# Seven-product blocks: VectorE's order changed, and two sums of weight quarters moved from GpSimd to VectorE

### What does this kernel compute?

```python
def squared_relu_mlp(x, w1, w2):
    return jnp.square(jax.nn.relu(x @ w1)) @ w2

# in each of the two layers, after the mixer
x = layer_norm(DEEPNORM_ALPHA * x + squared_relu_mlp(x, mlp_w1[layer], mlp_w2[layer]), ln2_g[layer], ln2_b[layer])
```

### Which lines change?

GpSimd no longer makes the two sums of weight quarters at the head of a block. VectorE makes them, between `low(0)` and `low(1)`. In VectorE's order the packing of the sample rows moves ahead of `operand(3)`; `low(3)` moves ahead of `total(2)`; the first bank of product 2 is taken in ahead of `total(3)` and the other three right behind it, ahead of `low(4)` and `operand(6)`; the four banks of product 3 are taken in ahead of `total(4)`; `operand(7)` and `operand(8)` move behind `low(5)` and `low(6)`; and the taking in of product 5 is cut into two pairs around `operand(9)`. The other engines' code is as before.

```diff
@@ -654,14 +654,8 @@
                 for j in range(4):
                     fill_low(z_slot(j), j % 2, Z_FILLS * l + j + 1)
                 with pool.Fori(0, N_Z) as i:
-                    f, a = 11 * i + (Z_FILLS * l + 4), 2 * i + 2 * N_Z * l
-
-                    pool.wait_ge(z_in[0], 32 * i + 16 * (14 * l + 3))
-                    pool.wait_ge(z_in[2], 32 * i + 16 * (12 * l + 1))
-                    pool.tensor_tensor(RAW[:, 2, :], RAW[:, 2, :], RAW[:, 0, :], ALU.subtract).then_inc(z_add, 1)
-                    pool.wait_ge(z_add, a + 1)
-                    pool.wait_ge(z_in[3], 32 * i + 16 * (12 * l + 1))
-                    pool.tensor_tensor(RAW[:, 4, :], RAW[:, 3, :], RAW[:, 2, :], ALU.subtract).then_inc(z_add, 1)
+                    f = 11 * i + (Z_FILLS * l + 4)
+
                     fill_low(z_slot(0), 0, f + 1)
                     fill_low(z_slot(1), 1, f + 2)
                     for n, (j, r) in enumerate(((2, 1), (3, 2), (0, 3), (1, 0), (2, 4), (3, 1), (0, 2), (1, 3), (2, 0))):
@@ -1449,6 +1443,13 @@
                     dve.tensor_copy(WS[:, slot, 0, :], RAW[:, r, :]).then_inc(z_hi, 1)
 
                 low(0, a11)
+                raw_in(0, 1)
+                raw_in(2, 1)
+                dve.tensor_tensor(RAW[:, 2, :], RAW[:, 2, :], RAW[:, 0, :], ALU.subtract).then_inc(z_add, 1)
+                dve.wait_ge(z_add, 2 * i + (2 * N_Z * l + 1))
+                raw_in(3, 1)
+                dve.wait_ge(z_split, fills)
+                dve.tensor_tensor(RAW[:, 4, :], RAW[:, 3, :], RAW[:, 2, :], ALU.subtract).then_inc(z_add, 1)
                 low(1, a12)
                 operand(1, z_slot(0), 0, unit=9, nth=1)
                 dve.wait_ge(z_add, 2 * i + (2 * N_Z * l + 2))
@@ -1457,13 +1458,13 @@
                 operand(2, z_slot(1), 1, unit=10, nth=1)
                 dve.wait_ge(z_split, fills + 2)
                 dve.tensor_tensor(RAW[:, 1, :], RAW[:, 4, :], RAW[:, 1, :], ALU.subtract).then_inc(z_late, 1)
-                operand(3, z_slot(2), 1, unit=11, late=2)
                 dve.wait_ge(zh_sq, 12 * i + (12 * N_Z * l + 12))
                 dve.tensor_tensor(KT[:, :, :], HR[:, 0:2, SEQ:NT], HR[:, 2:4, SEQ:NT], ALU.add)
                 link_z(dve.tensor_copy(PKZ[:, 0:4, 0, :], HR[:, :, SEQ:NT]), l, i, 1)
                 link_z(dve.tensor_copy(PKZ[:, 4:6, 0, :], KT[:, :, :]), l, i, 2)
                 dve.tensor_tensor(PKZ[:, 0:4, 1, :], HR[:, :, SEQ:NT], PKZ[:, 0:4, 0, :].bitcast(F32), ALU.subtract)
                 dve.tensor_tensor(PKZ[:, 4:6, 1, :], KT[:, :, :], PKZ[:, 4:6, 0, :].bitcast(F32), ALU.subtract).then_inc(z_packed, 1)
+                operand(3, z_slot(2), 1, unit=11, late=2)
                 taken_in(1, d4[0:2], Z_BANKS[0][0:2], ALU.add)
                 total(1, a21, a21, a22, ALU.add)
                 operand(4, z_slot(3), 2, unit=12)
@@ -1472,25 +1473,26 @@
                 low(2, a22)
                 operand(5, z_slot(0), 3, product=Z_FREE[0], nth=1)
                 taken_in(6, d1, Z_BANKS[1], ALU.add)
+                low(3, a21)
                 total(2, a11, a21, a11, ALU.subtract)
+                taken_in(10, d4[0:1], Z_BANKS[2][0:1], ALU.subtract)
                 total(3, a12, a12, a11, ALU.subtract)
-                low(3, a21)
+                taken_in(11, d4[1:4], Z_BANKS[2][1:4], ALU.subtract)
+                low(4, a12)
                 operand(6, z_slot(1), 0, product=Z_FREE[1])
-                taken_in(10, d4, Z_BANKS[2], ALU.subtract)
-                low(4, a12)
+                taken_in(14, d3, Z_BANKS[3], ALU.add)
                 dve.wait_ge(a_ready, 7 * i + (7 * N_Z * l + 3))
                 total(4, a22, a22, a11, ALU.subtract)
-                taken_in(14, d3[0:2], Z_BANKS[3][0:2], ALU.add)
-                operand(7, z_slot(2), 4, product=Z_FREE[2])
-                taken_in(16, d3[2:4], Z_BANKS[3][2:4], ALU.add)
                 taken_in(18, d4[0:1], Z_BANKS[4][0:1], ALU.add)
                 low(5, a22)
-                operand(8, z_slot(3), 1, product=Z_FREE[3], nth=2)
+                operand(7, z_slot(2), 4, product=Z_FREE[2])
                 taken_in(19, d4[1:4], Z_BANKS[4][1:4], ALU.add)
                 low(6, a11)
+                operand(8, z_slot(3), 1, product=Z_FREE[3], nth=2)
                 taken_in(22, [XT[:, N_TILES - 1, 512:1024]], (7,), ALU.add)
+                taken_in(23, d2[0:2], Z_BANKS[5][0:2], ALU.subtract)
                 operand(9, z_slot(0), 2, product=Z_FREE[4], nth=2)
-                taken_in(23, d2, Z_BANKS[5], ALU.subtract)
+                taken_in(25, d2[2:4], Z_BANKS[5][2:4], ALU.subtract)
                 operand(10, z_slot(1), 3, product=Z_FREE[5], nth=2)
                 taken_in(27, d4, Z_BANKS[6], ALU.add)
                 operand(11, z_slot(2), 0, product=Z_FREE[6], nth=2)
```

### What did one profiled run look like?

How to read it: one execution, slowest core, us unless ns; L and a number is a source line. 1 busy time by engine, 2 the same in 40 slices (tenths; PEclk the granted TensorE clock), 3 DMA queues, 4 the chain that set the end, 5 groups by cost and what they waited for, 6 DMA issues and landing times.

```text
span 2427.0 us, 35451 instructions
## 1 busy us (share of the span) xinstructions
PE 2335.8 (96%) x13822; PEld 2073.3 (85%) x13822; DVE 1301.7 (54%) x2312; ACT 640.9 (26%) x1260; POOL 633.2 (26%) x282
## 2 busy tenths in 40 slices
PE   8999999999999999999999899999999999999997
PEld 7988878898998998998999666688898898898896
DVE  3556566547437437355733756456645626626547
ACT  1223204211221211223300366505121221221223
POOL 2101212124324234223521100112133324324320
PEclk9999999999999999999999999999999999999999
DMA  5201231232322321322322467642232232232232
GB/s 176 63 26 36 89 99 57 83 105 73 109 89 71 116 89 62 124 85 73 120 67 70 172 237 276 257 48 70 70 122 92 80 103 92 80 103 90 83 97 99
DMA packets 69735, 245.95 MB, mean 101 GB/s; under 512 B 25584, under 2 KB 30320, under 8 KB 61040
## 3 DMA queue, kind: packets, MB, share of 16 engines
q1 hardware_dynamic: 52944, 173.68, 21.0%
q10 hardware_dynamic: 16688, 70.83, 9.7%
HBM read 230.33 MB, written 81.97 MB: 129 GB/s over the span
## 4 chain that ended last, share of the span: by engine, by line
PE 43%; issue 27%; POOL 14%; DVE 7%; DMA 5%; ACT 2%; SPq 1%; POOLq 0%; DVEq 0%; ACTq 0%
PE PS L1750 20%; PE PS L1826 13%; POOL WS L626 12%; DMA RAW<-in_zb 3%; PE PS L2027 2%; POOL RAW L664 1%; PE PS L2155 1%; PE PS L2129 1%; DMA WR<-in_w 1%; PE PS L1772 1%; PE PS L2194 1%; PE PS L2168 1%; DVE XT L1142 1%; PE PS L2143 1%; PE PS L1871 1%
## 5 line engine op out<-in xcount | busy, mean ns | idle before, releaser
L1750 PE MATMUL PS<-XS,WS 128*128 128x384 f32 (+1 forms) x7056 | 1191.6, 328 | 16.8 <-DVE XS L1058 11.0
L1750 PEld LDWEIGHTS PS<-XS,WS 128*128 128x128 f32 x7056 | 1165.8, 189 | 33.8 <-issue 20.7
L626 POOL TENSOR_TENSOR WS<-RAW,WS 128x1024 fp32r<-128x1024 f32 x140 | 344.6, 2462 | 723.3 <-DVE WS L1449 644.8
L2027 PE MATMUL PS<-WS,AR 128*128 128x512 f32 x2016 | 466.8, 390 | 15.4 <-DVE XT L1433 15.4
L2027 PEld LDWEIGHTS PS<-WS,AR 128*128 128x128 f32 x2016 | 377.0, 188 | 97.9 <-DVE XT L1433 20.4
L617 POOL TENSOR_TENSOR WS<-WR,WS 128x1024 fp32r<-128x1024 f32 x74 | 185.3, 2504 | 834.4 <-DVE WS L1068 834.4
L1420 DVE TENSOR_TENSOR AR<-HR,AR 128x1024 fp32r<-128x1024 f32 x84 | 116.3, 1385 | 422.5 <-ACT AR L871 422.5
L1433 DVE TENSOR_TENSOR XT<-XT,PS 128x512 f32<-128x512 f32 x360 | 233.2, 679 | 47.2 <-PE PS L2027 44.9
L878 ACT ACTIVATE RT<-PS 128x384 f32<-128x384 f32 (+1 forms) x144 | 68.2, 474 | 612.8 <-PE PS L1750 612.8
L1826 PE MATMUL PS<-WS,XS 128*128 128x512 f32 x768 | 179.9, 394 | 4.1 <-DVE XT L1289 4.1
L1826 PE MATMUL PS<-WS,HID 128*128 128x512 f32 x768 | 177.3, 390 | 0.0
(11 more groups left out here) (224 smaller groups left out, 1814.2 us busy)
## 6 DMA issues: line engine op xcount, KB each, us to landing
WR<-in_w SPq DMA_DIRECT2D x74, 512.0 KB, 3.7
out_d_ks<-in_cache_d_k ACTq DMA_DIRECT2D x96, 340.0 KB
out_d_vs<-in_cache_d_v ACTq DMA_DIRECT2D x96, 340.0 KB
RAW<-in_zw SPq DMA_DIRECT2D x56, 512.0 KB, 3.2
RAW<-in_zb SPq DMA_DIRECT2D x48, 512.0 KB, 5.5
KC<-in_kt SPq DMA_DIRECT2D x16, 1024.0 KB, 10.7
VCD<-in_cache_d_v SPq DMA_DIRECT2D x16, 1024.0 KB, 7.1
TG<-in_rows SPq DMA_DIRECT2D x10, 512.0 KB, 5.6
```

What stands on the lines that cost most here:

```text
L626: pool.tensor_tensor(WS[:, slot, 1, :], RAW[:, r, :], WS[:, slot, 0, :].bitcast(F32), ALU.subtract).then_inc(z_split, 1)
L1750: last = pe.matmul(out[:, 0:gw], WS[:, slot, a, (off + k) * P:(off + k + 1) * P], src[:, b, k, c0:c0 + gw], start=(n == 0), stop=(n == 3 * ...
L2027: last = pe.matmul(bank(Z_BANKS[op][e]), AR[:, op % 2, a, k, e * P:e * P + P], WS[:, z_slot(Z_OPERAND[op]), f, 512 * k:512 * k + 512], sta ...
```

### How long did it take before?

| | |
|---|---|
| median of 3 runs | 2427.0 us (2426.45 to 2431.1) |
| the profiled execution's own time | 2428.9 us |
| its span in the profile | 2427.0 us |
| granted TensorE clock, mean | 0.994 |
| PE busy (matmul) | 2335.8 us, 96% |
| DVE (VectorE) busy | 1301.7 us, 54% |
| ACT (ScalarE) busy | 640.9 us, 26% |
| POOL (GpSimd) busy | 633.2 us, 26% |

### What happened to the run time?

New time over old: 0.9868, so faster.

The changed kernel takes 2397.34 us (median of four runs, 2396.18 to 2397.94) against 2429.05 us for the kernel before (median of four; 2427.0 us was that of the first three): a ratio of 0.9868, with a 95% interval of 0.9851 to 0.9885. That is 31.7 us less. The prediction was 2404 us, with a range from 2399 to 2413: right in direction, too small in size. The profiled execution took 2397.79 us, its span is 2395.5 us, and the mean granted TensorE clock is 0.994, as before. Of all the runs told of here one stood apart, 12612.51 us for the kernel with product 2 taken in late again; it is left out of that kernel's figures, and its cause is not known.

The account below looks back on a forecast made before the run. The prediction took TensorE, busy 96% of the span, to bound the kernel where the change acts. Removing waits of 15.4 and 8.0 us gave 2427.0 - 23.4 = 2403.6 us, put at 2404, range 2399 to 2413.

Parts of the forecast that it names:

- Which waits would go: Twelve blocks: TensorE's waits for VectorE ahead of product 3 (15.4 us) and the sample rows' products (8.0 us) would go.
- a few tenths of a microsecond a block: Ahead of product 3: its second bank is read just about when TensorE wants it, so this much may stay.
- What held the packing up: Sample rows' packing: copy L1463 held off by GpSimd's fill; moved ahead of `operand(3)`, packing ends about 2.5 us earlier.
- What a stop costs: TensorE's stops in the blocks: removing them can hardly gain more than the waits' idle time, 23.4 us in all.
- The two sums on VectorE: Two VectorE operations of about 1.23 us in a 6.39 us gap between low parts; they do not move the end.
- The way to the other side: `total(1)`, `low(2)`, later casts behind new fills, held 2.4 us beyond slack per block: 28.8 us, 2432 us; slower: 0.04.

### Why the prediction had the cause right and the size too small

The main cause of the 31.7 us: in each of twelve blocks TensorE stopped for VectorE twice, ahead of the sample rows' products and ahead of product 3, and the changed order of VectorE removes both stops. A block went from 91.64 to 89.12 us; twelve times 2.52 us are 30.2 us. With the packing alone put back a block took 90.15 us; with the taking in of product 2 put back, in one piece behind `total(3)`, `low(3)` and `operand(6)`, it took 90.47 us; and with the two sums alone given back to GpSimd it took 89.12 us. The other moves of the change were not undone by themselves. From start to start of TensorE's work all 2.52 us lie at the two stops, and the last two products, ahead of which some of these moves act, take as long as before; whether the moves keep a new stop away was not tried.

**Which waits would go: right.** The prediction named the two waits, 8.0 and 15.4 us over the twelve blocks, and both are gone from the trace. It allowed for a few tenths of a microsecond a block to stay ahead of product 3, because the second bank looked to be read only just in time. Nothing stayed, but the reading was right: the bank is there only some 0.1 us before TensorE begins to load for it, and with the packing alone put back that load waits 0.2 us in each block.

**What held the packing up: right, and shown.** The prediction read the 2.50 us of a small copy as VectorE held off by a GpSimd fill running beside it. Without the fill beside it the copy takes 0.29 us; beside the whole fill of 2.39 us it takes 2.50 us, beside half the fill, 1.28 us, it takes 1.40 us, and it ends 0.1 to 0.2 us after the fill each time. The Trainium skill, on the page "SBUF — State Buffer" in the section "Who interferes with whom", says that a VectorE instruction in a two-port mode, which copies and casts can enter, contends with GpSimd for a shared port pair: whoever issues first has it for the whole instruction, and the other fully blocks. The trace agrees: the fill starts first (739.81 against 739.85 us in the kernel before), and the copy ends only behind it, with the numbers above.

**What a stop costs: wrong, and this is the step that failed.** The prediction said that the sum could hardly exceed 23.4 us, the idle time of the two waits; what a stop costs inside the matmuls around it was put at nothing. A block got 2.52 us shorter for 1.94 us of idle time; the other 0.58 us were in TensorE's busy time, 89.70 us before and 89.12 after for the same matmuls. From the starts of the matmuls, each of the two stops gave back about 0.15 us ahead of its idle time and about 0.14 us behind it. The 0.15 us ahead are what matmuls in a row overlap: one is recorded for 389 ns, but 48 of them start within 10.88 us, one every 227 ns, so at a stop the record of the last one still covers 389 - 227 = 162 ns in which the next could have started. The 0.14 us behind are a slower start: the eight sample products behind the stop took 1.95 us from start to start, and 1.82 without it. Most of that is the first matmul, recorded for 0.50 us instead of 0.39: its weight load starts together with it, where in an undisturbed stream it starts 0.22 us ahead, beside the matmul before. Twelve blocks with 0.58 us are 7.0 us: with them the sum is 2427.0 - 23.4 - 7.0 = 2396.6 us, close to the measured 2397.34 (from the median of four runs, 2429.05, it would be 2398.7). With the packing alone put back a block had 0.38 us more busy time, 0.10 us of it from the small wait of product 3's load, and with the taking in of product 2 put back 0.28 us more. So each stop costs about 0.28 us besides its idle time whichever way it is brought about, and no other part of the change is needed for it. The Trainium skill, on the page "TensorE: Matmul & The Clock Gate" in the section "Step-by-step: what each phase is for", says that the draining of one matmul overlaps the filling of the next, which is why matmuls in a row follow faster than one alone takes; the 227 ns against 389 agree with that in kind, but how much of the 162 ns is draining no run here shows. That the slower start behind a stop is the load that no matmul covers is read from the rows; no run tried it.

**The two sums on VectorE: right.** The prediction said that they move nothing, since they fit into a gap of 6.39 us of VectorE between two low parts and were off the path on GpSimd. With them back on GpSimd the block has the same length to 0.01 us.

**The way to the other side: it happened, and cost nothing.** The prediction's rival, for 2432 us, was that sums and casts now standing behind new fills would be held beyond their slack. They are held, but not beyond it: `total(1)` takes 2.46 us beside a fill, the mean of all hidden sums rose from 1228 to 1532 ns and that of the weights' casts from 685 to 850 ns, 36 us of VectorE's time in all (48 x 0.304 + 132 x 0.165). But TensorE waits for none of them: no such wait is left in a block, so the slack behind each was larger than its delay.

**What the time outside the blocks does.** In the profiled pair another 1.3 us lie in front of the blocks, where the granted clock was 0.52 over 3 us in one run and 1.00 in the other. The prediction could not have had it, and it is within what the runs of one kernel differ by: 2423.37 to 2434.12 us for the kernel before, with a mean clock of 0.997 to 0.992.

### What carries over to other kernels?

A stop of TensorE in a stream of matmuls costs its idle row and a bit more, here about 0.28 us; take the difference between start to start with the stop and start to start of an undisturbed stretch of the same matmuls, which the trace of the kernel before already holds, and do not call the idle row an upper bound. Look at the waits of the weight loads as well: a stop shorter than the overlap of two matmul records, here 0.16 us, need not stand in the matmuls' waits at all. A short VectorE copy that takes as long as the GpSimd instruction beside it may be held by it, and cutting that instruction short shows it, as here; then look for a place where no GpSimd instruction runs, or put there what nobody waits for. For effects of a few microseconds compare the length of a loop's block between traces, which here agrees to 0.02 us, rather than medians: single runs of one kernel lay up to 10.8 us apart, with different mean clocks.

### What was not expected of the hardware?

The length of a block repeats to 0.01 us between executions (89.12, 89.12 and 89.13 us in three kernels without stops), while the whole time of one kernel moves by 0.4% with the mean granted clock: the 13 runs of the kernel before went from 2423.37 us at 0.997 to 2434.12 us at 0.992. One place where it falls is known: behind the same wait of TensorE of 2.56 us the granted clock was 0.52 in one run and 1.00 in another. And a stop of TensorE can leave no idle time in its matmul rows: with the packing alone put back a weight load waited 0.2 us in each block, and products 1 to 4 took 0.10 us longer, with no wait of a matmul there.
